# Raw gate copies, hoisted function tables and half-by-half norms in the last stage of a decoder layer

### Which function is being tuned?

```python
def hybrid_mixer(x, ...):
    ...
    o_a = (o_a * jax.nn.silu(a_z.astype(f32)).reshape(hd)).reshape(B, S, DN_V).astype(x.dtype)
    y_a = o_a @ w_br_a
    ...
    o_b = dilated_sliding_window_attention(bq, bk, b_v.reshape(hb)).reshape(B, S, DIL_OUT)
    y_b = o_b @ w_br_b
    h = jax.nn.sigmoid(gate_a) * y_a + jax.nn.sigmoid(gate_b) * y_b
    return h @ w_mix_out

def layer_norm(x, g, b):
    mu = jnp.mean(xf, -1, keepdims=True)
    var = jnp.mean(jnp.square(xf - mu), -1, keepdims=True)
    return ((xf - mu) * lax.rsqrt(var + LN_EPS) * g + b).astype(x.dtype)

def reference(x, mem, ...):
    mix = hybrid_mixer(x, ...)
    x = layer_norm(DEEPNORM_ALPHA * x + mix, ln1_g[l], ln1_b[l])
    cross = memory_cross_attention(x, mem, w_xq[l], w_xkv[l], w_xo[l])
    x = layer_norm(DEEPNORM_ALPHA * x + cross, ln2_g[l], ln2_b[l])
    ffn = swiglu_ffn(x, w_ffn13[l], w_ffn2[l])
    x = layer_norm(DEEPNORM_ALPHA * x + ffn, ln3_g[l], ln3_b[l])
```

### Which lines change?

In `own_places`, the four gates ga0 to gb1 leave PSUM as plain copies, and after the last copy of transposed probabilities ScalarE takes one sigmoid over each whole gate (128x1024) in place. The second half of z is gated before the first exponential instead of after it. `table_of` runs a function on one column into an unused tile at five places, so that its table is loaded there. In the norm, the first half gets its scale and bias before the second half is centred.

```diff
+        s.gated = sem("op_gated")
...
+                def table_of(func):
+                    act.activation(unused[:, :], k.one_col[:, :], func)
+
...
                 gate("z0", z[:, H0], ACT.Silu)
-                splits(LAST_UNIT["z1"] + OWN_SLOTS - 1)
+                gate("z1", z[:, H1], ACT.Silu)
                 exps(0)
-                gate("z1", z[:, H1], ACT.Silu)
...
-                gate("ga0", ga[:, H0], ACT.Sigmoid)
+                gate("ga0", ga[:, H0], ACT.Copy)
...
-                gate("ga1", ga[:, H1], ACT.Sigmoid)
+                gate("ga1", ga[:, H1], ACT.Copy)
...
-                gate("gb0", gb[:, H0], ACT.Sigmoid)
+                gate("gb0", gb[:, H0], ACT.Copy)
...
-                gate("gb1", gb[:, H1], ACT.Sigmoid, ahead=4)
+                gate("gb1", gb[:, H1], ACT.Copy, ahead=4)
                 high_halves("oa", th)
                 splits(LAST_UNIT["gb1"] + OWN_SLOTS - 1)
                 copy_p(3)
+                for i, (t, name) in enumerate(((ga, "ga"), (gb, "gb"))):
+                    for n in range(2):
+                        act.wait_ge(pj_free(f"{name}{n}"), PJ_USE[f"{name}{n}"] // 2 + 1)
+                    act.activation(t[:, :], t[:, :], ACT.Sigmoid).then_inc(s.gated, 1)
                 splits(LAST_UNIT["ya0"] + OWN_SLOTS - 1)
...
                 high_halves("h", th)
+                table_of(ACT.Sqrt)
                 copy_xv()
...
                         high_halves("x1", th)
+                        table_of(ACT.Exp)
...
+                table_of(ACT.Sqrt)
                 high_halves("o", th)
                 splits(LAST_UNIT["xo1"] + OWN_SLOTS - 1)
                 deviation(1)
+                table_of(ACT.Silu)
                 high_halves("x2", th)
...
+                table_of(ACT.Sqrt)
                 deviation(2)
...
                         if n == 0:
                             dve.wait_ge(s.dev_done, i + 1)
                             dve.reciprocal(rs[:, i:i + 1], rs[:, i:i + 1]).then_inc(s.lnrs_done, 1)
-                    dve.wait_ge(s.lnrs_done, i + 1)
-                    for n, h in enumerate(halves):
+                        dve.wait_ge(s.lnrs_done, i + 1)
                         dve.wait_ge(s.gained, 2 * i + n + 1)
                         dve.scalar_tensor_tensor(out=X[:, h], in0=X[:, h], scalar=rs[:, i:i + 1], in1=rows[:, 1, h],
                                                  op0=ALU.mult, op1=ALU.add).then_inc(s.ready, 1)
...
-                    dve.wait_ge(pj_free(f"ga{i}"), PJ_USE[f"ga{i}"] // 2 + 1)
+                    dve.wait_ge(s.gated, 1)
...
-                    dve.wait_ge(pj_free(f"gb{i}"), PJ_USE[f"gb{i}"] // 2 + 1)
+                    dve.wait_ge(s.gated, 2)
```

More of the change, by code:

```diff
@@ L1535, in own_places @@
         bst, mv = sb("bst", [P, 3, 12]), sb("mv", [P, 3, 2])
-        rs = sb("rs", [P, 3])
+        rs, unused = sb("rs", [P, 3]), sb("unused", [P, 1])
         mx, nm, l, rl = (sb(n, [P, HG]) for n in ("mx", "nm", "l", "rl"))
```

### What does the profiler show before the change?

One profiled execution on the slowest core, in us unless ns is written; L12 is line 12 of the kernel. 1 busy time (PEld: TensorE's weight loads), 2 busy tenths in 40 slices (PEclk: granted clock), 3 DMA queues, 4 the chain that ended last, 5 costly groups with the idle time before them and its releaser, 6 DMA issues. The chain is left out here.

```text
span 967.3 us, 16600 instructions; the slowest of 8 cores (954.4 to 967.3 us)
## 1 busy us (share of the span) xinstructions
PE 893.0 (92%) x5232; PEld 755.4 (78%) x5232; DVE 627.5 (65%) x976; ACT 513.8 (53%) x910; POOL 62.0 (6%) x68
## 2 busy tenths in 40 slices
PE   5999999999999999999788999997798899979995
PEld 4878888888888888888677789975587698758884
DVE  4456665855758466574743836766784685588986
ACT  5255444554455544445443346555795566557764
POOL 0020020200102010020200000002120000000000
PEclk9999999999999999999999999999899899989999
DMA  7140100100010000100001534555765999389993
GB/s 243 56 130 9 38 22 27 40 23 23 23 45 22 24 27 19 45 23 23 2 1 33 196 107 167 174 174 162 248 205 149 309 318 298 133 262 317 338 322 123
DMA packets 34114, 118.49 MB, mean 122 GB/s; under 512 B 4208, under 2 KB 5616, under 8 KB 34032
## 3 DMA queue, kind: packets, MB, share of 16 engines
q1 hardware_dynamic: 33024, 113.78, 36.0%
q0 software_dynamic: 1008, 3.67, 1.7%
HBM read 116.91 MB, written 0.52 MB: 121 GB/s over the span
## 5 line engine op out<-in xcount | busy, mean ns | idle before, releaser
L219 DVE TENSOR_TENSOR wlo<-raw,whi 128x1024 fp32r<-128x1024 f32 x115 | 145.4, 1285 | 62.1 <-ACT whi L214 60.3
L214 ACT ACTIVATE whi<-raw 128x1024 fp32r<-128x1024 f32 x115 | 118.7, 1053 | 26.6 <-DMA raw<-in_weights 16.3
L224 PE MATMUL PP<-xh,whi 128*128 128x512 f32 (+2 forms) x320 | 125.8, 393 | 2.1 <-ACTq L1178 2.1
L226 PE MATMUL PP<-xh,wlo 128*128 128x512 f32 (+2 forms) x320 | 116.3, 363 | 0.0
L225 PE MATMUL PP<-xl,whi 128*128 128x512 f32 (+2 forms) x320 | 116.0, 362 | 0.0
L245 PE MATMUL PP<-whi,xh 128*128 128x512 f32 x166 | 70.4, 424 | 8.8 <-DVE wlo L219 6.2
L226 PEld LDWEIGHTS PP<-xh,wlo 128*128 128x128 f32 x320 | 60.9, 190 | 9.8
L224 PEld LDWEIGHTS PP<-xh,whi 128*128 128x128 f32 x320 | 61.4, 192 | 8.9 <-issue 2.2
L247 PE MATMUL PP<-whi,xl 128*128 128x512 f32 x166 | 67.6, 407 | 0.0
L246 PE MATMUL PP<-wlo,xh 128*128 128x512 f32 x166 | 67.4, 406 | 0.0
L225 PEld LDWEIGHTS PP<-xl,whi 128*128 128x128 f32 x320 | 61.4, 192 | 6.3
(11 more groups left out here) (397 smaller groups left out, 2087.7 us busy)
## 6 DMA issues: line engine op xcount, KB each, us to landing
raw<-in_weights SPq DMA_DIRECT2D x153, 512.0 KB, 5.3
pr<-in_weights SPq DMA_DIRECT2D x20, 512.0 KB, 9.8
oa<-in_weights SPq DMA_DIRECT2D x10, 512.0 KB, 8.6
qT<-in_weights SPq DMA_DIRECT2D x10, 512.0 KB, 9.2
ga<-in_weights SPq DMA_DIRECT2D x10, 512.0 KB, 8.6
xn<-in_x_frame SPq DMA_DIRECT2D x8, 512.0 KB, 12.5
turned_p<-in_ln_g POOLq DMA_DIRECT2D x3, 512.0 KB, 6.9
turned_p<-in_ln_b POOLq DMA_DIRECT2D x3, 512.0 KB, 9.1
```

The costliest lines, as they stand in the source:

```text
L214: act.activation(split_part(k, u, 0), tiles(k.raw[raw_slot(u)]), ACT.Copy).then_inc(k.w_rounded, 1)
L219: dve.tensor_tensor(split_part(k, u, 1), tiles(k.raw[raw_slot(u)]), split_part(k, u, 0).bitcast(F32), ALU.subtract).then_inc(k.w_split, 1)
L224: pe.matmul(out, w_hi, x_hi, start=first, stop=False)
L226: return pe.matmul(out, w_lo, x_hi, start=False, stop=last)
```

### How fast was the old version?

| what | value |
|---|---|
| time, median of 2 runs | 970.23 us (969.11 to 971.36) |
| the profiled execution: its time / its span on the slowest core | 970.21 us / 967.3 us |
| PE / DVE / ACT busy, share of the span | 92% / 65% / 53% |
| mean granted TensorE clock of the eight cores | 0.978 to 0.984 |
| 660 to 700 us: PE busy, ACT busy, granted clock, DMA share | 29.13 us, 27.39 us, 0.87, 0.70 |
| 700 to 740 us: the same | 36.33 us, 34.16 us, 0.96, 0.57 |
| 740 to 766 us: the same | 21.75 us, 11.43 us, 0.98, 0.86 |
| 766 to 830 us: the same | 63.70 us, 38.19 us, 0.96, 0.96 |
| 830 to 865 us: the same | 26.98 us, 20.30 us, 0.90, 0.53 |
| 865 to 945 us: the same | 80.00 us, 57.75 us, 1.00, 0.99 |
| 945 to 968 us: the same | 11.97 us, 8.61 us, 0.89, 0.27 |

### What was expected?

From about 665 us the bound was TensorE waiting on ScalarE until 740 us, weight loads to 766 us, then both together. The sum 4 + 1.3 + 0.7 + 1.1 = 7.1 us gave 963 us, range 957 to 968 us.

### Faster or slower?

Change in run time: -0.89%.

With the change the kernel takes 962.65 us (median; 971.36 us for the kernel before in the same rounds). The ratio is 0.9911, with a 95% interval of 0.9889 to 0.9933: 8.7 us, faster beyond the noise and within 2%. Executions in which one die's clock had dropped are left out of the ratios in this document but not of the medians, so a ratio is to be read ahead of a median.

The account below looks back on a forecast made before the run.

Parts of the forecast that it names:

- The gates and z: Table loads between 687 and 728 us go, one load and two sigmoids come near 736 us: net 4.5 us, 4 kept.
- a vanished wait of 2.1 us: Transposes at 696 us waited 2.10 us for the copy of the probabilities; this wait should vanish.
- 1.5 us of slow matmuls: Matmuls behind the wait at 696 us, 0.63 us each at the lower clock instead of 0.40, save some 1.5 us.
- the wait of TensorE for the split of oa: Transposes at 729 us waited 3.34 us behind table loads; the wait should shrink by 1.5 us.
- The forecast cost of a later first exponential: At the start of the softmax, exps(0) starts 0.6 us later, set against the savings.
- The loads carry the gain on: Weight loads at 742 us begin when VectorE frees a slot, so they move too; 4 us counted as kept.
- The Exp load before the cross-attention softmax: Removing this table load ahead of the cross-attention softmax saves 1.3 us.
- The second norm: Its Sqrt load and earlier first half save 2 us; with loads 99% busy from 865 to 945 us, 0.7 counted.
- The last norm: Removing the Sqrt load of the last norm saves 1.1 us.
- The time that the forecast put on the other side: Sigmoids of 3.3 us delay weight splits at 736 us and the loads, cancelling the gain: about 971 us; slower, chance 0.02.

Follow-up runs that it names:

- the later parts alone: The kernel before with five functions loaded ahead and the norms half by half, gates and z as before; ratio to before 1.0025 (0.998 to 1.007).

### Why was the prediction right on the time and wrong on its terms?

The forecast was 963 us, in a range of 957 to 968 us; the kernel took 962.65 us. The main cause of the gain is that ScalarE no longer switches function tables between the gates and the exponentials: there were nine loads of 1.28 us between 685 and 731 us and there are two. When one-column Sigmoids brought them back (eight loads), with the gates still raw copies, the time from the first exponential to the transposes of ob went from 51.8 back to 58.1 us (60.0 us before), and up to the end of the kernel 6.2 of the 7.6 us gained in the mean of the cores were gone again. With only z1's gate back behind the first exponential it took 54.6 us. With the raw gates and the z order alone, the kernel had a ratio to before of 0.990, as good as the whole change (0.991); with the later parts alone no gain can be seen (1.0025, interval 0.998 to 1.007). The steps of the sum came out like this:

- **The gates and z, forecast 4.5 us of which 4 kept; measured 7.5 us of which 7.1 kept.** The time is that from the square root of the oa norm to the transposes of ob, 78.2 us before and 70.7 us after. The mechanism was right and the term was sized too small. First, between the first and the second exponential 4.87 us went, where a vanished wait of 2.1 us and 1.5 us of slow matmuls had been counted. The Silu load and the gate of z1 had also stood between the first exponential and ga1, which needs z1's bank: TensorE waited 0.84 us for it at 689.82 us, and no longer does. Second, the wait of TensorE for the split of oa shrank by 2.1 us, not 1.5 us; ScalarE now stands idle for 0.98 us until it can copy oa's transposes. Third, the matmuls of ya0 behind that wait had run at 0.63 us each and now run at 0.39 us, which gave 1.22 us; the forecast counted the clock behind one wait and not behind the other. The forecast cost of a later first exponential, 0.6 us, is the length of z1's gate that now stands ahead of it (0.58 us); the 0.68 us measured is no firmer, as the time up to the first exponential differs by over 2 us between cores.
- **The loads carry the gain on: right.** From the transposes of ob to those of x1 the time was 52.3 us before and 52.7 us after. VectorE frees the raw slots earlier, and the weight load that opens the load-bound stretch starts 7.5 us earlier in the mean of the cores, so that stretch moved as a whole. On single cores it takes 49 to 54 us in either kernel, so a loss of less than about 1 us in it would not be seen.
- **The Exp load before the cross-attention softmax, forecast 1.3 us; measured 0.** This step failed. The load was really gone, but it had never been on the path: TensorE goes from the cross scores to one more unit of the memory values before it transposes the probabilities. TensorE's timeline before, on core 4:

```profile
827.57 3.62 PE L1810 MATMUL SC<-K 128*128 128x256 f32 x16
...
833.79 1.11 PE L1702 MATMUL TR<-ident,V 128*128 128x128 f32 x8
```

and after, on core 7:

```profile
819.06 3.62 PE L1811 MATMUL SC<-K 128*128 128x256 f32 x16
...
825.28 1.04 PE L1703 MATMUL TR<-ident,V 128*128 128x128 f32 x8
```

The transposes start 6.22 us after the scores in both, and neither row has idle time in front of it. Before, with the load, the exponentials were in time already. The first four transposes need two of them and the other four the rest; ScalarE's rows on core 4 show the end of the second and of the last:

```profile
832.88 0.20 ACT L1968 ACTIVATION_READ_ACCUMULATOR V<-SC,xnm 128x1 f32 x1
...
833.78 0.21 ACT L1968 ACTIVATION_READ_ACCUMULATOR V<-SC,xnm 128x1 f32 x1
```

The second was done 0.71 us before the transposes start at 833.79 us, and the last during the first four of them. After, on core 7, all four are done at 824.87 us, 0.41 us before the transposes start:

```profile
824.67 0.20 ACT L1977 ACTIVATION_READ_ACCUMULATOR V<-SC,xnm 128x1 f32 x1
```

- **The second norm, forecast 0.7 us; measured 0.73 us, but for another reason.** The forecast took 2 us in place, less what waits for weights take back. In place it was 0.73 us. VectorE's timeline after:

```profile
847.10 0.16 DVE L2071 RECIPROCAL rs<-rs 128x1 f32<-128x1 f32 x1
847.44 0.75 DVE L2074 SCALAR_TENSOR_TENSOR mask<-mask,rs,turned_p 128x512 f32<-128x512 f32 x1 [0.18 <-DVE rs L2071]
848.11 0.75 DVE L2067 SCALAR_TENSOR_TENSOR mask<-mask,mv,turned_p 128x512 f32<-128x512 f32 x1
848.96 0.75 DVE L2074 SCALAR_TENSOR_TENSOR mask<-mask,rs,turned_p 128x512 f32<-128x512 f32 x1
849.63 1.22 DVE L219 TENSOR_TENSOR wlo<-ga,whi 128x1024 fp32r<-128x1024 f32 x1
850.76 0.68 DVE L2017 TENSOR_TENSOR xl<-TR,xh 128x512 fp32r<-128x512 f32 x1
```

The first half is ready at 848.19 us (847.44 + 0.75), and its transposes start 1.2 us sooner after the last sum than before. But VectorE takes a weight split (849.63 us, 1.22 us) and the second half ahead of the low part of the first half (850.76 us), which the first FFN matmul needs; that matmul starts at 851.70 us. The table load before had been partly covered too: VectorE stood idle for 0.53 us for the square root, not for 1.28 us. Whether the loads of the FFN take back any of the 0.73 us was not settled: the FFN took 97.6 us before and 97.4 us after, but from 96 to 100 us on single cores and runs.
- **The last norm, forecast 1.1 us; measured 0.51 us up to the last VectorE instruction, and a loss of 0.5 us up to the end.** This step failed too. The whole load was counted less a little, but before VectorE centred the first half while the table was loaded, and waited only for the rest. VectorE's timeline before, the reciprocal on core 7:

```profile
961.81 0.16 DVE L2059 RECIPROCAL rs<-rs 128x1 f32<-128x1 f32 x1 [0.90 <-ACT rs L1895]
```

and after, on the same core:

```profile
952.51 0.16 DVE L2071 RECIPROCAL rs<-rs 128x1 f32<-128x1 f32 x1
952.86 0.75 DVE L2074 SCALAR_TENSOR_TENSOR mask<-mask,rs,turned_p 128x512 f32<-128x512 f32 x1 [0.18 <-DVE rs L2071]
...
954.37 0.75 DVE L2074 SCALAR_TENSOR_TENSOR mask<-mask,rs,turned_p 128x512 f32<-128x512 f32 x1
```

The 0.90 us of idle time is what there was to win, and the new order gives some of it back: the scale of the first half at 952.86 us waits 0.18 us for the reciprocal just ahead of it, where the centring of the second half had stood between them.

The forecast left out the store that follows. SyncE stores each half as it is ready, and the span ends when the second store has landed. Before, on core 7, the second store in SyncE's timeline, and its row in the view of DMA issues (KB, us from issue to landing):

```profile
964.02 0.34 SPq L1663 DMA_DIRECT2D out<-mask  x1
out<-mask SPq DMA_DIRECT2D x1, 256.0 KB, 2.0
```

and after, on the same core:

```profile
955.20 0.34 SPq L1664 DMA_DIRECT2D out<-mask  x1
out<-mask SPq DMA_DIRECT2D x1, 256.0 KB, 3.0
```

Counted from the second sum of the last norm, the second store is issued 0.5 us earlier (5.26 instead of 5.77 us) and lands 0.5 us later (8.28 instead of 7.79 us, means of the cores). With the later parts alone the store takes 3.0 us as well, and with the gates and z alone 2.0 us as before. So the later parts bring the longer store; why it takes longer no run shows.

The time that the forecast put on the other side, 971 us, rested on the two sigmoids at 731 us delaying the weight splits behind them. The load and sigmoids do take 3.2 us ahead of these four splits, but the work ahead of them ends more than 6 us earlier, so the splits start at 733.59 us (core 7) where they started at 736.65 us (core 4). So the sum was nearly right partly by luck: one term was 3.1 us too small and two were 2.9 us too large together. The time came out closer than the gain did: the kernel before took 971.4 us beside the new one, not the 970.2 us that the forecast started from, and the gain was 8.7 us where 7.1 us had been forecast.

By the Trainium skill, page "ScalarE: Activation LUTs", section "What ACT_TABLE_LOAD costs", a switch is a load of about 1283 ns and a drain of about 1380 ns, 2.66 us in all. The trace agrees on the load, 1.28 us. It does not show the drain: the next instruction starts 1.29 us after the load does (695.75 and 697.04 us with the loads put back). An estimate by the page for the seven loads fewer would be 18.6 us of ScalarE's time; by the trace's 1.29 us it is 9.0 us, and the time from the first exponential to the transposes of ob became 8.15 us shorter. Here the measured 1.29 us is the price to count with.

### What carries over to other kernels?

Where an engine that feeds TensorE switches tables between functions, copy the raw values out and take the rare function over all of them once; here that left two loads of nine, while hoisting single loads elsewhere was worth little. Before a hoisted load is counted, look at what the consumer does in the meantime: a load in front of a softmax gives nothing when TensorE has other work until then, and beside a VectorE instruction only the idle time that is left counts. For each TensorE wait that a change removes or shortens, count the matmuls behind it that run at the lower clock as well; here that was over 1 us for each of two waits. Where a last step is done half by half, follow the store to its landing: the last instruction came 0.5 us earlier here, and the result was stored 0.5 us later.

### What did the runs show of the hardware that was not expected?

A wait of TensorE that shrinks without vanishing can save more than its own length. After a wait of 3.34 us the matmuls ran at 0.63 us each (the 1.2 GHz level; granted clock 0.85 over the 10 us around them), and after a wait of 1.20 us at the same place at 0.39 us (2.4 GHz; granted clock 1.00). The stretch behind it became 1.22 us shorter with the same work in it.

A store that is issued earlier can land later. With the two stores of 256 KB issued 0.66 us apart (core 7) each took about 2.0 us from issue to landing; with 1.52 us between them the first took about 2.0 us and the second 3.0 us, on all eight cores and in all four kernels that have the half-by-half norm. What makes the second one slower stays open.
